# Forget gates, their logarithm, scans and decays two to three tiles earlier in the attention of a hybrid decoder layer

**Profiler page.** One profiled execution on the slowest core, in us unless ns is written; L12 is line 12 of the kernel. 1 busy time (PEld: TensorE's weight loads), 2 busy tenths in 40 slices (PEclk: granted clock), 3 DMA queues, 4 the chain that ended last, 5 costly groups with the idle time before them and its releaser, 6 DMA issues.

```text
span 1440.5 us, 27690 instructions
## 1 busy us (share of the span) xinstructions
PE 1386.3 (96%) x10238; PEld 1310.9 (91%) x10238; DVE 1009.4 (70%) x1738; ACT 712.5 (49%) x1412; POOL 636.9 (44%) x416
## 2 busy tenths in 40 slices
PE   6999999999999998899998999999999999999998
PEld 5887989899879887669998999999999999999998
DVE  6547565855495557857598877778878777786952
ACT  6537454755565555364464444443444444454452
POOL 0000310030004002222139999999999985464840
PEclk9999999999999999999999999999999999999999
DMA  8321113110311031745411444334323448976862
GB/s 280 102 72 33 30 33 104 30 45 17 105 45 31 19 103 60 233 144 184 119 50 32 134 133 133 124 113 133 97 83 115 133 147 280 332 220 199 250 197 75
DMA packets 175127, 171.61 MB, mean 119 GB/s; under 512 B 9400, under 2 KB 145085, under 8 KB 175037
## 3 DMA queue, kind: packets, MB, share of 16 engines
q1 hardware_dynamic: 173790, 169.61, 37.6%
q10 hardware_dynamic: 1246, 0.79, 0.2%
HBM read 125.98 MB, written 44.39 MB: 118 GB/s over the span
## 4 chain that ended last, share of the span: by engine, by line
PE 44%; issue 3%; DVE 3%; DMA 3%; POOL 2%; ACT 1%; SPq 0%; DVEq 0%; ACTq 0%; POOLq 0%
PE f_up L2389 8%; PE f_up L2391 8%; PE f_up L2390 8%; PE f_gp L2391 6%; PE f_gp L2389 6%; PE f_gp L2390 6%; DMA f_stage<-a_d 1%; POOL f_qlo L2356 1%; PE f_dn L2389 1%; PE f_dn L2390 1%; PE f_dn L2391 1%; DMA f_ksum<-w_down 1%; DVE f_act L2991 0%; DMA s_d<-f_ksum 0%; DMA a_d<-f_u 0%
## 5 line engine op out<-in xcount | busy, mean ns | idle before, releaser
L143 PE MATMUL z_ps<-h_hi,w_hi 128*128 128x352 f32 x600 | 203.0, 338 | 0.0
L145 PE MATMUL z_ps<-h_hi,w_lo 128*128 128x352 f32 x600 | 195.4, 326 | 0.0
L144 PE MATMUL z_ps<-h_lo,w_hi 128*128 128x352 f32 x600 | 194.8, 325 | 0.0
L2356 POOL TENSOR_TENSOR f_qlo<-f_raw,f_qhi 128x512 fp32r<-128x512 f32 x88 | 159.0, 1817 | 44.3 <-ACT f_qhi L2650 23.9
L2360 POOL TENSOR_TENSOR f_bring<-f_braw,f_bring 128x512 fp32r<-128x512 f32 x77 | 113.9, 1487 | 95.4 <-ACT f_bring L2681 95.2
L601 POOL TENSOR_TENSOR room<-room 128x1056 f32<-128x1056 f32 x4 | 9.7, 2433 | 312.9 <-ACT room L1269 312.9
L2356 POOL TENSOR_TENSOR f_qlo<-f_sum,f_qhi 128x512 fp32r<-128x512 f32 x66 | 119.3, 1821 | 10.5 <-ACT f_qhi L2650 10.4
L2991 DVE TENSOR_TENSOR f_act<-f_stage,f_act 128x264 fp32r<-128x264 f32 x132 | 92.1, 719 | 41.7 <-ACT f_act L2694 41.7
L143 PEld LDWEIGHTS z_ps<-h_hi,w_hi 128*128 128x128 f32 x600 | 114.8, 191 | 1.8 <-issue 1.3
L144 PEld LDWEIGHTS z_ps<-h_lo,w_hi 128*128 128x128 f32 x600 | 115.3, 192 | 0.3
L145 PEld LDWEIGHTS z_ps<-h_hi,w_lo 128*128 128x128 f32 x600 | 114.5, 191 | 0.0
(11 more groups left out here) (470 smaller groups left out, 5004.9 us busy)
## 6 DMA issues: line engine op xcount, KB each, us to landing
f_stage<-a_d SPq DMA_DIRECT2D x132, 132.0 KB, 3.1
w_raw<-w_in SPq DMA_DIRECT2D x28, 512.0 KB, 4.1
a_d<-f_u SPq DMA_DIRECT2D x11, 1056.0 KB, 8.6
f_raw<-w_gate SPq DMA_DIRECT2D x22, 512.0 KB, 6.1
f_raw<-w_up SPq DMA_DIRECT2D x22, 512.0 KB, 5.1
f_braw<-w_down SPq DMA_DIRECT2D x44, 256.0 KB, 3.8
f_ksum<-w_down SPq DMA_DIRECT2D x33, 256.0 KB, 3.4
s_d<-f_ksum SPq DMA_DIRECT2D x11, 768.0 KB
```

The costliest lines, as they stand in the source:

```text
L143: nc.tensor.matmul(out, whi[:, k, :], hi[:, k, :], start=(k == 0), stop=False)
L144: nc.tensor.matmul(out, whi[:, k, :], lo[:, k, :], start=False, stop=False)
L145: last = nc.tensor.matmul(out, wlo[:, k, :], hi[:, k, :], start=False, stop=(k == chunks - 1))
L2356: tt(qlo[i][:, :, :], source(b, i), qhi[i][:, :, :].bitcast(F32), ALU.subtract).then_inc(aw_ready, 1)
```

**Old kernel.**

| what | value |
|---|---|
| time, median of 3 runs | 1442.72 us (1440.51 to 1442.81) |
| the profiled execution's own time, and its span | 1442.31 us, 1440.5 us |
| TensorE busy | 1386.3 us (96%) |
| VectorE busy | 1009.4 us (70%) |
| ScalarE busy | 712.5 us (49%) |
| GpSimd busy | 636.9 us (44%) |

**Task.**

```python
def hgrn_chunk(S, q, logf, kk, v):
    b = jnp.cumsum(logf, axis=2)
    dec = jnp.exp(jnp.where(causal, b[:, :, :, None, :] - b[:, :, None, :, :], -jnp.inf))
    A = jnp.einsum('bhtk,bhsk,bhtsk->bhts', q, kk, dec)
    o = jnp.einsum('bhts,bhsv->bhtv', A, v) + jnp.einsum('bhtk,bhkv->bhtv', q * jnp.exp(b), S)
    S_new = jnp.exp(b_last)[..., None] * S + jnp.einsum('bhsk,bhsv->bhkv', kk * jnp.exp(b_last - b), v)
    ...
def hgrn_mixer(rq, rf, ri, rg, S0, lb, g_norm, chunk):
    f = lb + (1.0 - lb) * jax.nn.sigmoid(rf)
    logf = jnp.log(f)
    kk = 1.0 - f
    ...
    o = rms_norm(o, g_norm) * jax.nn.silu(rg)
```

**Patch.** In ScalarE's order the sigmoid of the forget gates moves from behind tile 3's exponentials to ahead of tile 2's, the logarithm from behind tile 4's to ahead of tile 3's, and the two exponentials of decays by one tile and about one place. The sigmoid of the output gates stays where it was. In VectorE's order `forget` moves from behind `maxima(4)` to ahead of `maxima(2)`, `decays` (the scans) from behind `maxima(5)` to behind `maxima(3)`, `key_decays` and `decayed_queries` from behind `maxima(6)` to behind `maxima(4)` and `maxima(5)`, and `decayed_keys` from behind `combine(6)` to ahead of it. No operation is added or left out.

```diff
--- before.py
+++ after.py
@@ -1257,33 +1257,36 @@
                     exponentials(h, 1)
                     if h:
                         output_inverse(h - 1)
-                    f(2), turned(h, 0), gate(0), high(chunk_of(h, RQ_POS))
+                    f(2), turned(h, 0)
+                    act.wait_ge(z_free, unit_of(h, F_POS, 2) + 1)
+                    a(S1, KK, ACT.Sigmoid).then_inc(sf_ready, 1)
+                    gate(0), high(chunk_of(h, RQ_POS))
                     exponentials(h, 2)
-                    attended(h, 0), gate(1), turned(h, 1), gate(2)
+                    attended(h, 0), gate(1), turned(h, 1)
+                    act.wait_ge(f_ready, h + 1)
+                    a(S1, S1, ACT.Ln).then_inc(lf_ready, 1)
+                    gate(2)
                     exponentials(h, 3)
                     attended(h, 1)
                     act.wait_ge(z_free, unit_of(h, G_POS, 2) + 1)
-                    a(S1, KK, ACT.Sigmoid).then_inc(sf_ready, 1)
                     if h:
                         act.wait_ge(or_normed, h)
                     a(S2, RG, ACT.Sigmoid).then_inc(gate_ready, 1)
                     rq(0), high(chunk_of(h, RI_POS)), turned(h, 2), rq(1)
                     exponentials(h, 4)
                     attended(h, 2), turned(h, 3)
-                    act.wait_ge(f_ready, h + 1)
-                    a(S1, S1, ACT.Ln).then_inc(lf_ready, 1)
                     rq(2)
+                    act.wait_ge(b_ready, h + 1)
+                    a(S1, B, ACT.Exp).then_inc(eb_ready, 1)
                     attended(h, 3)
                     exponentials(h, 5)
                     ri(0), turned(h, 4), turned_rest(h, 4)
-                    act.wait_ge(b_ready, h + 1)
-                    a(S1, B, ACT.Exp).then_inc(eb_ready, 1)
+                    act.wait_ge(dk_ready, h + 1)
+                    a(S2, S2, ACT.Exp).then_inc(ek_ready, 1)
                     if h + 1 < H:
                         high(chunk_of(h + 1, Q_POS))
                     attended(h, 4)
                     exponentials(h, 6)
-                    act.wait_ge(dk_ready, h + 1)
-                    a(S2, S2, ACT.Exp).then_inc(ek_ready, 1)
                     ri(1), turned(h, 5), turned_rest(h, 5)
                     attended(h, 5)
                     exponentials(h, 7)
@@ -1648,25 +1651,25 @@
                     maxima(h, 1)
                     from_a(h, "k1", KTOK, 4, 8), from_b(h, "k2", KTOK, 8, 9)
                     combine(h, 1)
+                    forget(h)
                     maxima(h, 2)
                     if h:
                         output_scale(h - 1)
                     weight_low(chunk_of(h, RQ_POS))
                     combine(h, 2)
                     maxima(h, 3)
+                    decays(h)
                     combine(h, 3)
                     maxima(h, 4)
-                    forget(h)
+                    key_decays(h)
                     weight_low(chunk_of(h, RI_POS))
                     combine(h, 4)
                     maxima(h, 5)
-                    decays(h)
+                    decayed_queries(h)
                     combine(h, 5)
                     maxima(h, 6)
-                    key_decays(h)
-                    decayed_queries(h)
+                    decayed_keys(h)
                     combine(h, 6)
-                    decayed_keys(h)
                     maxima(h, 7)
                     from_a(h, "kd0", KDT, 0, 4)
                     if h + 1 < H:
```

**Estimate beforehand.** The prediction took TensorE to bound the kernel, with only its waits to be won: 5 us in four heads and somewhat under 1 us at the last turn, 1442.7 less 5.5, about 1437.2 us, range 1434.5 to 1441.0.

**Effect.** Change in run time: -0.53%.

| | before | after |
|---|---|---|
| time, median of 6 runs each | 1441.80 us (1439.98 to 1442.81) | 1433.93 us (1431.20 to 1436.49) |
| ratio of times | | 0.9947 (95%: 0.9934 to 0.9959) |
| profiled execution, its span | 1440.5 us | 1433.1 us |
| mean granted clock of the profiled execution | 0.986 | 0.988 |

What follows compares the result with a forecast made beforehand.

Steps and rivals of the forecast that it cites:

- VectorE's late tiles: Tiles 5 to 7 of each head, where VectorE has no gap and scans and decayed keys delay the softmax steps.
- 1.3 us per head: Part to be won of roughly 2.4 us of late-tile waits per head; 5 us in four heads.
- somewhat under 1 us more: Extra gain at the last head's turn, which waits 2.8 us for a combined tile.
- The table loads are free: On ScalarE, two more loads per head, 10.3 us in all, fall where it waits anyway; counted as nothing.
- The thin margin: On VectorE, the forget gates should end about 0.2 us before tile 2's scores arrive.
- The bad case: Forget gates end after tile 2's scores, loads delay exponentials: half of 10.3 us shows, nothing is won, 1448 us.
- the sum is 1442.7 less 5.5: Whole kernel: starting time 1442.7 us less 5.5 us of won waits, about 1437.2 us.
- the 12.5 us of waits within reach: TensorE's waits in four heads: 7.6 us for exponentials, 2.1 us for VectorE's copies, 2.8 us in the last head's turn.

**Why the prediction was right in its mechanism and small in its size.**

**The main cause of the gain** is the one forecast: VectorE's late tiles. Before, the scans, the decays and the decayed keys stood in VectorE's order between the softmax steps of tiles 5 to 7, and TensorE waited there for exponentials and combined tiles; ScalarE, which makes the exponentials, had itself waited for VectorE's maxima (2.63 us ahead of tile 6's in the second head). With this work one to three tiles earlier, a head's stretch from its first scores to its recurrence goes from 82.18 to 80.97 us. With the new order in heads 0 to 2 alone, heads 1 and 2 took 80.97 us and the last head its old 82.83 us, and the kernel was 3.7 us faster: each head gains by itself, and the recurrences between them don't give it back.

**Point by point.** Forecast were 1.3 us per head; 1.21 us were measured in the second head. Tile 6's maxima were to start 0.9 us earlier in the head and tile 7's 2.2 us; counted from the head's first scores (before 213.37, after 210.98 us) they started 0.75 us earlier (273.71 against 270.57 us) and 1.93 us earlier (283.30 against 278.98 us). The last head's turn of tile 7 (the transposes of its combined tile) was to win somewhat under 1 us more; its wait went from 2.83 to 1.96 us. The waits that became shorter in the heads sum to 5.2 us by the profile's list, for a forecast of 5.5. Not forecast was that the last head doesn't keep its part: just behind it TensorE's scores of the sample tokens wait for VectorE's copies of their keys, 0.2 or 0.3 us in all three traces with the old order in the last head and 1.2 us in all five with the scans and decays earlier there.

**Two parts pay, not one.** With the decayed keys alone put back, TensorE's wait for exponentials stayed at 4.5 us (7.6 before, 4.4 after), while the turns' waits returned to 2.8 and 2.1 us, and the kernel was 4.6 us faster than before (3.2 to 6.2) instead of 7.6 or, measured again, 6.0. The times alone don't part the two kernels; the traces do: the scans and decays give 0.76 us per head, the keys 0.45 us per head and 0.8 us in the last turn.

**The table loads are free here**, as forecast. Parting the sigmoids and moving the logarithm adds eight loads of 1.28 us. With the early sigmoid alone, which adds the same eight, the kernel took 1441.15 us beside 1441.09 (ratio 1.0005, 0.9993 to 1.0017), and TensorE's waits were within 0.2 us those of before. A load of the second head in the changed kernel, on ScalarE's timeline:

```profile
231.98 0.27 ACT L1149 ACTIVATE room<-TA 128x128 f32<-128x128 f32 x1
232.27 1.28 ACT L1262 ACT_TABLE_LOAD   x1
233.56 1.09 ACT L1262 ACTIVATE room<-room 128x1056 f32<-128x1056 f32 x1
...
237.08 1.28 ACT L1142 ACT_TABLE_LOAD   x1
238.84 0.37 ACT L1142 ACTIVATE room<-S,farb 128x128 f32<-128x128 f32 x1 [0.48 <-DVE farb L1483]
```

The load ahead of tile 2's exponentials ends while ScalarE would wait anyway, with 0.48 us to spare. The Trainium skill's page "ScalarE: Activation LUTs" (What ACT_TABLE_LOAD costs) gives 1283 ns for the load, as here, and a drain of about 1380 ns with it, 2.66 us for every switch. These rows show no drain: the load starts 0.02 us after the copy's end, and the sigmoid 0.01 us after the load.

**The thin margin held.** The forget gates were to end 0.2 us before tile 2's scores; VectorE waited 0.22 us for those scores. The bad case, in which late forget gates and loads that show bring 1448 us, did not come about.

**What failed is the step "the sum is 1442.7 less 5.5"**: it counts the waits within reach and takes everything else as fixed, so the base and the stretches that the change doesn't touch stand in it with no difference. It forecast 1437.2 us with 1434.5 as the lower end, and 1433.9 us were measured.

The base was 0.9 us too high: 1442.7 us was the median of three runs, the six runs of the comparison gave 1441.8, and later runs of the same kernel 1441.1 (35) and 1439.9 us (11). A gain forecast as a difference should be judged as one: 5.5 us stand against 7.6 (5.9 to 9.5) and, in a second measurement of the changed kernel, 6.0 us (4.3 to 7.9).

The rest is about 2 us, and the profiled executions show where such amounts come from (us; "recurrences" are those behind the first three heads, from their first product to the next head's first scores):

| stretch | before | changed | changed, second trace |
|---|---|---|---|
| up to the first head's first scores | 79.56 | 79.71 | 80.06 |
| first head | 76.95 | 75.59 | 74.38 |
| second and third head | 164.36 | 161.93 | 161.87 |
| three recurrences | 169.44 | 169.41 | 167.03 |
| last head's first scores to the output projection | 143.98 | 142.29 | 141.27 |
| output projection and MLP | 806.24 | 804.19 | 807.39 |

In the first pair the heads give 3.8 us and the last head with what follows it 1.7 us, together the 5.5 us that were forecast; 2.05 us more lie in the output projection and the MLP, in which the change moves nothing and which took 804.2 to 807.7 us in the eight traces. In the second trace that gain is absent (807.39 us) and 2.4 us lie in the recurrences instead, where the granted clock stayed at 2.4 GHz; in the kernel before it fell to 1.2 GHz in two of the three. That trace's first head is short by the clock too (granted 0.98, beside 0.96 before). So in these traces the excess over the forecast comes mostly from stretches that the change leaves alone and from TensorE's clock, which differ from run to run. What in the output projection and MLP differed isn't shown, and traces of single executions don't settle it for the timed runs.

The clock behind the last head's turn looked at first like a second effect of the shorter wait. In the kernel before, a turn that had waited 2.83 us was followed by work at 1.2 GHz, and 14 products took 3.06 us; in the first trace of the changed kernel the turn had waited 1.96 us, the clock stayed at 2.4 GHz, and the same products took 1.73 us. A second trace of the changed kernel had the slow products again, 2.78 us behind a wait of 1.95 us. With the last turn's wait alone put back to 2.83 us the loss was 0.4 us by the ratios and 2.4 us by the medians, which decides nothing. And of the 3.56 us by which the last head's stretch was shorter in the first trace, 1.69 us were left at the output projection. So that one fall of the clock isn't a reliable part of the gain.

Whether the clock stays up more often after the change is open. The changed kernel's 11 runs had a mean granted clock of 0.990, 46 runs of the kernel before 0.987. Among 35 runs of the kernel before, a straight line through the pairs falls by about 0.6 us per 0.001 of clock. As an estimate from these, the difference is worth 1 to 2 us; in the second measurement alone, with 0.989 beside 0.988, it is worth half a microsecond. That is argued from the records, not isolated by a run.

**What stays open**: how much the last head adds in timed runs. Its own waits are about 1.9 us shorter, of which 0.9 us come back as a longer wait for the sample tokens' keys; the new order in the last head alone measured 0.7 us (0.7 slower to 2.2 faster), and the two kernels with the new order in a part of the heads (heads 0 to 2, the last) add up to 4.4 us, less than the 6.0 and 7.6 us of the whole, though within the intervals.

**What to carry to other kernels.**

When two engines work in strict order and one's idle time lies early in a stage and the other's waits late, move side work to the early gap, and read from the timelines what is left behind: here 4.5 of the 12.5 us of waits within reach were won, since the late tiles are also held by the chain from VectorE's maxima over ScalarE's exponentials to the next combination (VectorE now waits 1.18 and 1.55 us there with no side work in front of it). Follow a won wait to the next engine that has to be ready: behind the last head VectorE wasn't, and 0.9 us came back. Extra table loads are worth buying where they end inside a wait that the engine has anyway. For changes of half a per cent, forecast a difference and not a time, and leave room for a clock that differs from run to run.

**What the runs showed of the hardware.**

- A wait of 2.8 us on TensorE in front of the last turn was followed by work at 1.2 GHz in all five traces that have it (14 products in 2.59 to 3.19 us); a wait of 1.95 or 1.96 us was so in one of three (2.78 us), and not in two (1.73 us). The Trainium skill's page "TensorE: Matmul & The Clock Gate" (Part 1: The HAM clock gate) says that the throttled state is the default and that activity releases it, and that the same kernel has different numbers of slow matmuls in different runs. No run here shows the default state; the second agrees, as the same 14 products took 1.73 us in one trace of the changed kernel and 2.78 us in the other.
- TensorE falls to 1.2 GHz at different ones of a few recurring places. Three alike places are the ends of the first three heads, at about 196, 332 and 468 us: of the eight traces five show a low granted clock at the first (0.79 or 0.80 in a window of 8 us), and none shows it at all three. One such fall costs 1.1 us: the recurrences with it took 56.8 to 56.9 us (11 of 24), those without it 55.7 to 55.8. Single runs of one kernel lie up to 8.4 us apart (1438.4 to 1446.8 us with the early sigmoid alone), more than this change is worth.
- Stretches that the clock spares repeat closely: the second and the third head, with the changed order, took 80.91 to 80.99 us in all eight cases, in three different kernels.
